# A decoder layer on one core: block 0's second gate projection in two column halves of the TensorE array

## The chip, the cores and the metric

One core of a Trainium2 chip runs the whole kernel. The metric is the device time of the program in microseconds (us), as a median over runs. All arithmetic is float32. A float32 matrix product of the program stands in the trace as two weight loads and two matmuls, so the trace counts twice as many instructions of each kind as the program has calls of `mm`.

## The reference, cut to what matters

One layer of a decoder works on 256 tokens of width 2048. The part around the change is the sparse attention branch and the gates that merge the two branches:

```
proj = h @ w_in                       # split in hq, hf, hi, hg, aq, ..., gate_a, gate_b
ya = hgrn2_branch(...) @ w_branch_a
yb = dsa_branch(aq, ...) @ w_branch_b
mix = (sigmoid(gate_a) * ya + sigmoid(gate_b) * yb) @ w_mix_out
h = layer_norm(ALPHA * h + mix)
```

Behind it come cross-attention into a memory of 256 rows and a retrieval step (PEER): each token chooses 128 of 16384 experts and reads one row of `peer_u` and one row of `peer_v` (8 KB each) for every one of them. `gate_b` is the product of all tokens of `h` with a 2048 x 2048 matrix; the change touches how that product is made for the first 128 tokens.

## The kernel before, in words

The 256 tokens are done in two blocks of 128 (`tb` 0 and 1). For each block, `trunk(tb)` runs all projections one after the other on TensorE (the `pe` program, in one fixed order), then the gathers of expert rows are issued by GpSimd (L716) once block 0's choices are made. Block 1's trunk runs while block 0's rows are gathered; block 1's rows come last.

**Weights** lie in HBM in units of 2048 x 256 (2 MB each). SyncE loads them in the order of use into a ring of three buffers (`RING = 3`, L524); the load of a unit waits until TensorE has done the unit that held the buffer before (`proj_done`).

**A unit on TensorE** is `unit(...)` (L729 to L753). It goes over the 16 slices `k` of the contraction. With `rows` true (tokens on the output's partitions) each `k` is one product: the 128 x 128 piece of the activations (`act_t`, features on partitions, tokens on columns) is the stationary operand, the 128 x 256 sub-matrix of the weights streams through, and 128 tokens x 256 columns add up in a PSUM bank. With `rows` false each `k` is two products of 128 moving columns. The line that issues all of these is L751. `xt` is the transposed input of the block.

**The order around the change.** `sparse_pair(tb, i)` works through this list, where "AQ" is the attention query and "GB" the second gate:

```
SPARSE = (("AQ", 0), ("AQ", 1), ("GB", 0), ("AQ", 2), ("GB", 1), ("AQ", 3), ("GB", 2), ("GB", 3))
```

Each entry has two units and is cut into four quarters (n = 0 to 3). A GB quarter is 8 of the 16 slices of one unit. Between quarters of block 0 the attention steps of the same block are put in:

```
first_block = {(1, 1): (keys_values, 0), (1, 3): (logits, 0), (2, 1): (turn_probs, 0), (2, 3): (attend, 0),
               (3, 1): (keys_values, 1), (3, 3): (logits, 1), (4, 1): (turn_probs, 1), (4, 3): (attend, 1),
               (5, 1): (keys_values, 2), (5, 3): (logits, 2), (6, 1): (turn_probs, 2), (6, 2): (attend, 2),
               (6, 3): (keys_values, 3), (7, 0): (logits, 3), (7, 2): (turn_probs, 3)}
```

keys_values is L916 and L922, logits is L935, turn_probs is the transposes of L830, attend is L953. Between logits and turn_probs VectorE and ScalarE make the softmax (L2029 to L2038; L2038 is its last operation, on which turn_probs waits). ScalarE evacuates each step's bank (L1269). After the list `unit_begun` (L765) and `unit_ended` (L772) start the next projection.

**Other products that the prediction uses.** `hg_updates` (L861) contracts over 64 tokens: the operands of its first products lie on partitions 0 to 63, those of the next on partitions 64 to 127, and the two groups write different banks. `spread_row` (L987) has products with one contraction row and 512 moving columns: the first two rows stand on one partition, the next two 64 partitions further (`VECTOR_AT`), each writing its own bank. L1088 is one product with 32 contraction rows, 16 stationary columns and 384 moving columns. L1249 adds gathered rows in products of 128 x 128 by 128 x 512.

Of the kernel before, what the change touches and what calls it, by code (L numbers as in the profile page):

```python
# [15 lines left out]
P = 128  # L16
# [3 lines left out]
KT = D // P  # L20
UN = 256
# [67 lines left out]
def sparse_unit(name, j):  # L89
    return U_AQ + 4 * j + 2 * (name == "GB")  # L90
# [83 lines left out]
def used_to(s):  # L174

    return s + 1 - summed_to(s)
# [97 lines left out]
def trunk_layer(nc, x_tok, x_cols, mem_cols, units, const, hits, rel_bias, lb_logits, hg_norm, ln2_cols, kv_g, ik_g, ik_b,  # L274
# [3 lines left out]
    with ExitStack() as ctx:  # L278
# [12 lines left out]
        def inside(region, at, n):  # L291
            return region[:, at:at + n]
# [33 lines left out]
        xt = R_X  # L326
# [10 lines left out]
        rows = [inside(rows_area, n * D, D) for n in range(SLOTS)] + [inside(w_ring, n * D, D) for n in range(2 * RING)] + [scores]  # L337
# [63 lines left out]
        def bank_free(s):  # L401

            for name in ("CK", "CV"):
                end = STEP[0, name, UPM - 1] + 1
                if end <= s < end + 4:
                    return end if s > end else end - 1
            return s - 3
# [22 lines left out]
        def weights(tb, u):  # L430

            if (tb, u) == APART:
                return w_apart
            return W_aside[ASIDE[tb, u]] if (tb, u) in ASIDE else W[RING_AT[tb, u] % RING]

        def tile_of(w, k):

            if w is w_apart:
                place, first = [piece for piece in w_apart if piece[1] <= k][-1]
                return place[:, (k - first) * UN:(k - first + 1) * UN]  # L440
            return w[:, k * UN:(k + 1) * UN]

        def weights_in(tb, u):

            if (tb, u) == APART:
                return apart_landed, 64
            if (tb, u) in ASIDE:
                return aside_landed[ASIDE[tb, u]], 16
            return w_landed[RING_AT[tb, u] % RING], 16 * (RING_AT[tb, u] // RING + 1)
# [276 lines left out]
        def _(pe):  # L726
            mm = nc.tensor.matmul

            def unit(tb, u, step, at, rows, act_t, width=P, halves=(0, 1), ks=range(KT), inputs=None, cols=UN):  # L729

                s = STEP[step]
                w, bank = weights(tb, u), PJ[s % 4]
                parts = 2 if not rows or width > P else 1
                for n in [n for n in halves if n < parts]:
                    if n == 0 and ks[0] == 0:
                        if (tb, u) != (0, U_CKV):
                            pe.wait_ge(*weights_in(tb, u))
                        if at == 0 and s >= 4:
                            pe.wait_ge(evac_done, bank_free(s))
                    for k in ks if n == halves[0] else range(KT):  # L740
                        if inputs and n == 0:
                            inputs(k)
                        if rows:
                            lhs = act_t[:, k * width + n * P:k * width + (n + 1) * P]
                            rhs = tile_of(w, k)[:, 0:cols]
                            first = at + n * UN
                        else:
                            lhs = tile_of(w, k)[:, n * P:(n + 1) * P]
                            rhs = act_t[:, k * width:(k + 1) * width]
                            first = at + n * width  # L750
                        ins = mm(bank[:, first:first + rhs.shape[1]], lhs, rhs, start=k == 0, stop=k == KT - 1)  # L751
                    if n == parts - 1 and k == KT - 1:
                        ins.then_inc(proj_done, 1)  # L753

# [21 lines left out]
            def pair(tb, u, step, rows, act_t, inputs=None):  # L776
                unit(tb, u, step, 0, rows, act_t, inputs=inputs)
                unit(tb, u + 1, step, UN, rows, act_t)
# [183 lines left out]
            def sparse_pair(tb, i):  # L962

                name, j = SPARSE[i]
                for n in range(4):
                    u, at, step = sparse_unit(name, j) + n // 2, n // 2 * UN, (tb, name, j)
                    if name == "GB":
                        unit(tb, u, step, at, True, xt, ks=range(n % 2 * KT // 2, (n % 2 + 1) * KT // 2))
                    else:
                        unit(tb, u, step, at, False, xt, halves=(n % 2,))  # L970
                    if tb == 0 and (i, n) in first_block:
                        act, g = first_block[i, n]
                        act(0, g)
                    elif tb == 1 and i:
                        (keys_values, logits, turn_probs, attend)[n](1, i - 1)
# [97 lines left out]
            def trunk(tb):  # L1073
# [44 lines left out]
                for i in range(len(SPARSE)):  # L1118
                    sparse_pair(tb, i)
# [111 lines left out]
            for s in range(SOON, TB * NE):  # L1231
                tb, e = divmod(s, NE)
# [5 lines left out]
                if not on_vector(s):  # L1238
                    n = used_to(s)
# [8 lines left out]
                    for c in range(4 if s < HALVED else 2):  # L1248
                        ins = mm(Y[c], diag[:, n % 4 * P:(n % 4 + 1) * P], rows[b][:, c * 512:(c + 1) * 512],  # L1249
                                 start=n == first_used[tb], stop=False, skip_group_check=True)  # L1250
# [1077 lines left out]
```

## Time and profile before

| what | value |
|---|---|
| median of 3 runs | 2970.11 us (2969.86 to 2970.15) |
| profiled execution, span from first to last instruction | 2966.0 us |
| profiled execution, time of its own beside the span | not listed; the span is 4.1 us under the median |
| TensorE matmuls busy | 2542.4 us (86%) |
| TensorE weight loads busy | 2099.9 us (71%) |
| VectorE busy | 1430.7 us (48%) |
| GpSimd busy | 833.1 us (28%) |
| ScalarE busy | 449.1 us (15%) |
| DMA moved | 1088.98 MB, mean 367 GB/s |

The busy time of a group of matmuls is the time in which at least one of them runs. The mean duration of one matmul is longer than its share of that, since matmuls are pipelined: the next begins before the end of the one before, and the ends are modelled. What one costs is therefore read from the distance between starts. In a timeline row that merges a run of matmuls, that is (length of the row minus the duration of the last one) / (count - 1).

### The profile page before, as it was taken

How to read it: one execution, taken by the hardware profiler on the slowest of the kernel's cores; microseconds unless marked ns; L12 is line 12 of the kernel's file. 1: busy time of each engine (PE TensorE's matmuls, PEld its weight loads, DVE VectorE, ACT ScalarE, POOL GpSimd, SP SyncE). 2: the span in 40 equal slices, each digit the busy share in tenths (PEclk: the TensorE clock that was granted, in tenths of full speed). 3: DMA queues.
4: the chain of work that ended last, by engine and by line, in shares of the span. 5: the costliest groups of instructions: out<-in, count | busy, mean ns of one | idle time of the engine just before them, and what ended most of it. 6: DMA issues, size and time to landing. Idle time of an engine off the chain costs nothing. (4 is left out here: it accounts for less than half of the span.)

```text
span 2966.0 us, 35344 instructions
## 1 busy us (share of the span) xinstructions
PE 2542.4 (86%) x14940; PEld 2099.9 (71%) x14940; DVE 1430.7 (48%) x1841; ACT 449.1 (15%) x981; POOL 833.1 (28%) x551
## 2 busy tenths in 40 slices
PE   8999999999999999999994997689798866665555
PEld 8999998998999899999984886578673322222212
DVE  0124401000241176775447665646658757556666
ACT  1221100121111012111100220011110112111111
POOL 1000000000000033233213433324245565655663
PEclk9999999999999999999997999889899888887887
DMA  8776488877848899999999999999999999999997
GB/s 341 272 296 233 172 327 305 296 298 279 307 168 345 308 373 425 422 405 424 425 425 420 414 422 423 423 409 423 412 374 422 421 422 422 421 421 422 421 422 327
DMA packets 125437, 1088.98 MB, mean 367 GB/s; under 512 B 13640, under 2 KB 20472, under 8 KB 27488
## 3 DMA queue, kind: packets, MB, share of 16 engines
q1 hardware_dynamic: 48448, 533.74, 45.6%
q0 software_dynamic: 76832, 552.99, 45.0%
q8 instruction: 118, 1.93, 0.3%
q14 instruction: 39, 0.32, 0.0%
HBM read 1077.23 MB, written 9.44 MB: 366 GB/s over the span
## 5 line engine op out<-in xcount | busy, mean ns | idle before, releaser
L751 PE MATMUL PS<-arena 128*128 128x128 f32 (+1 forms) x10624 | 1585.0, 311 | 35.7 <-DMA arena<-units 25.4
L751 PEld LDWEIGHTS PS<-arena 128*128 128x128 f32 x10624 | 1471.4, 193 | 136.5 <-DMA arena<-units 29.0
L1752 DVE CUSTOM_DVE_ANT_0 arena<-arena 128x2048 f32<-128x2048 f32 x256 | 586.8, 2292 | 303.8 <-DMA arena<-peer_u,arena 295.2
L1249 PE MATMUL PS<-arena 128*128 128x512 f32 x960 | 513.5, 693 | 244.0 <-DMA arena<-peer_v,arena 225.4
L716 POOL DMA_INDIRECT arena<-peer_u,arena x256 | 419.6, 1639 | 711.5 <-DVE arena L1752 378.9
L1249 PEld LDWEIGHTS PS<-arena 128*128 128x128 f32 x960 | 207.7, 224 | 550.1 <-issue 493.2
L716 POOL DMA_INDIRECT arena<-peer_v,arena x256 | 393.1, 1536 | 497.1 <-DVE arena L1762 157.1
L1762 DVE SCALAR_TENSOR_TENSOR arena<-arena 128x2048 f32<-128x2048 f32 x134 | 315.1, 2352 | 150.2 <-DMA arena<-peer_v,arena 147.3
L1269 ACT ACTIVATE arena<-PS 128x512 f32<-128x512 f32 (+3 forms) x154 | 79.4, 516 | 1131.4 <-PE PS L751 867.9
L784 PE MATMUL PS<-arena 128*128 128x128 f32 x1792 | 202.6, 275 | 3.4 <-DVE arena L1984 3.2
L784 PEld LDWEIGHTS PS<-arena 128*128 128x128 f32 x1792 | 201.3, 192 | 5.1 <-DVE arena L1984 3.6
L830 PE MATMUL PS<-arena 128*128 128x128 f32 x214 | 37.4, 309 | 101.2 <-DVE arena L2150 30.5
L1713 ACT ACTIVATE arena<-arena 128x128 f32<-128x128 f32 x122 | 49.0, 402 | 495.6 <-PE PS L1249 494.9
L830 PEld LDWEIGHTS PS<-arena 128*128 128x128 f32 x214 | 28.8, 159 | 109.0 <-issue 33.1
L683 POOL DMA_DIRECT2D arena<-ln_rows x2 | 1.3, 644 | 363.8 <-DVE arena L2150 363.8
L1973 DVE TENSOR_TENSOR arena<-arena 128x1024 f32<-128x1024 f32 x64 | 78.4, 1225 | 26.1 <-PE PS L784 16.6
L2029 DVE TENSOR_TENSOR arena<-PS,arena 128x512 f32<-128x512 f32 x12 | 8.3, 691 | 130.8 <-PE PS L935 112.3
L2045 DVE SCALAR_TENSOR_TENSOR arena<-arena 128x512 f32<-128x512 f32 x16 | 11.1, 692 | 117.0 <-ACT arena L1269 116.9
L673 POOL DMA_DIRECT2D rb_scratch<-arena x8 | 4.6, 569 | 216.6 <-ACT arena L1269 216.6
L2091 DVE TENSOR_REDUCE arena<-PS 128x1 f32<-128x256 f32 x8 | 3.4, 425 | 101.7 <-PE PS L1028 101.7
L1885 DVE TENSOR_TENSOR arena<-PS,arena 128x512 f32<-128x512 f32 x8 | 5.5, 692 | 96.5 <-ACT arena L1316 96.5
L1923 DVE TENSOR_TENSOR arena<-arena 128x512 f32<-128x512 f32 x8 | 5.5, 693 | 89.3 <-ACT arena L1269 89.2
(210 smaller groups left out, 1244.6 us busy)
## 6 DMA issues: line engine op xcount, KB each, us to landing
arena<-units SPq DMA_DIRECT2D x242, 2048.0 KB, 10.5
arena<-w_ukv SPq DMA_DIRECT2D x16, 512.0 KB, 12.0
arena<-ln_rows POOLq DMA_DIRECT2D x4, 1024.0 KB, 16.0
arena<-peer_u,arena POOLq DMA_INDIRECT x256, 24.0
arena<-peer_v,arena POOLq DMA_INDIRECT x256, 24.2
rb_scratch<-arena POOLq DMA_DIRECT2D x8, 384.0 KB, 9.2
arena<-rb_scratch SPq DMA_DIRECT2D x12, 256.0 KB, 11.1
arena<-units SPq DMA_DIRECT2D x8, 256.0 KB, 6.1
```

Of the source, the lines that this page charges most:

```text
L716: nc.gpsimd.indirect_dma_start(out=rows[b], out_offset=None, in_=peer_u if kind == "U" else peer_v, in_offset=bass.IndirectOffsetOnAxis(ap ...
L751: ins = mm(bank[:, first:first + rhs.shape[1]], lhs, rhs, start=k == 0, stop=k == KT - 1)
L784: ins = mm(bank[:, 0:P], lhs, rhs, start=start and k == 0, stop=k == KT // 2 - 1, skip_group_check=True)
L830: return nc.tensor.transpose(dst, src, ident)
L1249: ins = mm(Y[c], diag[:, n % 4 * P:(n % 4 + 1) * P], rows[b][:, c * 512:(c + 1) * 512], start=n == first_used[tb], stop=False, skip_group_ ...
L1269: mark(fn(dst, src, how, scale=scale), evac_done, evacuated(tb, name, j))
L1713: mark(fn(diag[:, n % 4 * P:(n % 4 + 1) * P], ident, ACT.Copy, scale=gh), diag_done, n)
L1752: mark(v.tensor_tensor_reduce(rows[b], rows[b], h_tok[tb], 1.0, 0.0, ALU.mult, ALU.add, dots[tb][:, e:e + 1]), dot_done, s + 1)
L1762: mark(v.scalar_tensor_tensor(sums[tb], rows[b], gates[tb][:, e:e + 1], sums[tb], ALU.mult, ALU.add), v_summed, summed_to(s))
L1973: mark(v.tensor_tensor(dst, a, b, how), w_summed, 4 * n + i + 1)
L2029: link(v.tensor_tensor(lg, B[2], biases, ALU.add))
L2045: link(v.scalar_tensor_tensor(cols, cols, ALPHA, yz[j % 2], ALU.mult, ALU.add))
```

## The change

In block 0 alone, each product of the second gate projection is issued as two: tokens 0 to 63 as stationary operand of 64 columns, writing partitions 0 to 63 of the bank, then tokens 64 to 127, writing partitions 64 to 127. Both stream the same 128 x 256 sub-matrix of the weights. Block 1 and all other projections are as before.

```diff
-            def unit(tb, u, step, at, rows, act_t, width=P, halves=(0, 1), ks=range(KT), inputs=None, cols=UN):
+            def unit(tb, u, step, at, rows, act_t, width=P, halves=(0, 1), ks=range(KT), inputs=None, cols=UN, token_halves=False):
...
-                        ins = mm(bank[:, first:first + rhs.shape[1]], lhs, rhs, start=k == 0, stop=k == KT - 1)
+                        if token_halves:
+                            for t in (0, 64):
+                                ins = mm(bank[t:t + 64, first:first + UN], lhs[:, t:t + 64], rhs, start=k == 0, stop=k == KT - 1)
+                        else:
+                            ins = mm(bank[:, first:first + rhs.shape[1]], lhs, rhs, start=k == 0, stop=k == KT - 1)
...
-                        unit(tb, u, step, at, True, xt, ks=range(n % 2 * KT // 2, (n % 2 + 1) * KT // 2))
+                        unit(tb, u, step, at, True, xt, ks=range(n % 2 * KT // 2, (n % 2 + 1) * KT // 2), token_halves=tb == 0)
```

## Rows read from the trace of the kernel before

**Rows 1.** The page: 40 slices of the span, TensorE, its clock, DMA.
```profile
PE   8999999999999999999994997689798866665555
PEclk9999999999999999999997999889899888887887
DMA  8776488877848899999999999999999999999997
```
**Rows 2.** Busy time by stretch; columns as in the first line.
```profile
core 0: us, PE busy (x) PEld busy (x) DVE busy (x) ACT busy (x) POOL busy (x), PEclk, DMA share, GB/s
560.00:690.00 130.00, 130.00 (x888) 122.11 (x887) 11.07 (x19) 31.91 (x63) 0.00 (x0) 1.00 0.75 275
690.00:1050.00 360.00, 357.80 (x2428) 335.10 (x2428) 78.67 (x114) 38.14 (x89) 3.65 (x6) 1.00 0.75 287
1050.00:1450.00 400.00, 389.42 (x3084) 376.81 (x3083) 272.07 (x503) 73.04 (x109) 126.85 (x68) 0.99 0.99 415
1450.00:2190.00 740.00, 599.68 (x3515) 538.34 (x3515) 428.01 (x395) 99.74 (x189) 238.47 (x144) 0.91 1.00 415
2190.00:2966.00 776.00, 519.33 (x978) 209.44 (x974) 519.31 (x591) 124.19 (x395) 447.41 (x301) 0.84 0.99 413
```
**Rows 3.** Waits of the SyncE queue, 520 to 1050 us: in total, times, longest.
```profile
SPq L524 <- PE PS L751: 359.8, 50, 13.9
```
**Rows 4.** Timeline of GpSimd, the first gather: start, length, what.
```profile
1061.40 2.31 POOL L716 DMA_INDIRECT arena<-peer_u,arena  x1 [155.55 <-DVE arena L1817]
```
**Rows 5.** Groups by line and shape, 560 to 690 us, matmuls and weight loads.
```profile
L751 PE MATMUL PS<-arena 128*128 128x256 f32 x256 | 56.9, 379 | 0.0
L751 PE MATMUL PS<-arena 128*128 128x128 f32 x453 | 51.6, 275 | 0.0
L751 PEld LDWEIGHTS PS<-arena 128*128 128x128 f32 x707 | 99.0, 191 | 6.3
```
**Rows 6.** Timeline, quarters of the gate with the attention steps between them.
```profile
586.05 6.78 PEld L751 LDWEIGHTS PS<-arena 128*128 128x128 f32 x32
586.16 7.07 PE L751 MATMUL PS<-arena 128*128 128x256 f32 x32
...
591.77 0.69 DVE L2038 TENSOR_TENSOR arena<-arena 128x512 f32<-128x512 f32 x1 [0.21 <-DVE arena L2036]
...
593.07 0.60 PE L830 MATMUL PS<-arena 128*128 128x128 f32 x4
...
661.20 3.62 PE L751 MATMUL PS<-arena 128*128 128x256 f32 x16
```
**Rows 7.** Timeline of TensorE: products with one contraction row; then full ones.
```profile
2188.98 1.99 PE L987 MATMUL PS<-arena 1*128 1x512 f32 x8 [0.53 <-ACT arena L1269]
...
2189.94 0.60 PE L987 MATMUL PS<-arena 1*128 1x512 f32 x2
...
2334.58 4.13 PE L1249 MATMUL PS<-arena 128*128 128x512 f32 x9
```
**Rows 8.** Timeline of TensorE and durations: products with 64 contraction rows.
```profile
111.21 0.61 PE L751 MATMUL PS<-arena 128*128 128x128 f32 x4
111.75 1.71 PE L861 MATMUL PS<-arena 64*128 64x128 f32 x16
113.39 0.70 PE L751 MATMUL PS<-arena 128*128 128x256 f32 x2
...
L861 PE MATMUL PS<-arena x16: 272/272/373, 111.7 to 113.2; 64*128 64x128 f32 x16
```
**Rows 9.** Timeline and durations: the product with 16 stationary columns, and its neighbours.
```profile
65.57 0.81 PE L751 MATMUL PS<-arena 128*128 128x256 f32 x3
66.31 0.81 PE L1088 MATMUL PS<-arena 32*16 32x384 f32 x2
67.06 0.55 PE L830 MATMUL PS<-arena 128*128 128x128 f32 x3
...
L1088 PE MATMUL PS<-arena x2: 481/486/491, 66.3 to 66.6; 32*16 32x384 f32 x2
...
66.31 0.10 PEld L1088 LDWEIGHTS PS<-arena 32*16 32x16 f32 x2 [0.33 <-issue]
```

## The prediction

> **What bounds the kernel now.** I read the page first, for the stage. In its 40 slices TensorE stands at 8 or 9 tenths up to slice 20, at full clock, while DMA stands at 7 or 8 tenths up to slice 14 and at 9 from there to the end [rows 1]. So the kernel has a first part that TensorE bounds and a second that memory traffic bounds. The table of busy time by stretch makes that sharp: from 560 to 690 us, where block 0's sparse pairs lie, a matmul runs in all of the 130.00 us, with the full clock and 275 GB/s; from 690 to 1050 us it is 357.80 of 360; from 1050 us on DMA is at 0.99 to 1.00 of its engines and moves 413 to 415 GB/s until the end [rows 2]. In the first part the weights are no limit: the queue of loads waits 359.8 us for TensorE between 520 and 1050 us [rows 3]. The first gather goes out at 1061.40 us after waiting for VectorE's choice, which waits for block 0's trunk [rows 4].
>
> From this follows how a time put into block 0's gate carries: TensorE hides it nowhere (130.00 of 130), the first gather and block 1's weight loads start later by as much, and behind them stands a stretch that moves a fixed number of bytes at a fixed rate. A microsecond there is a microsecond at the end, whichever its sign; only 2.2 us of idle TensorE time lie between 690 and 1050 us, so no more than that is absorbed.
>
> **The change, part by part.** The profiled execution has a span of 2966.0 us, 4.1 under the median of the runs; I make the sum on the span and add the 4.1.
>
> *What is there.* The gate has 8 units of 16 products, 128 products, each in two matmuls: the 256 matmuls of 256 columns from 560 to 690 us [rows 5] are exactly these. In a run of 32 the row is 7.07 us long, the last one lasts 0.379, so a start comes every (7.07 - 0.379) / 31 = 0.216 us [rows 6]. A product costs 0.432 us, all of them 256 x 0.216 = 55.3 us. The weight loads run beside them.
>
> *What becomes of it.* 256 matmuls become 512, of the same 256 moving columns. Narrower weights do not shorten a matmul: the one with 16 stationary columns still has 0.33 us from start to start for 384 columns, 0.00085 us each, where a full one has 0.216 / 256 = 0.00084 [rows 9]. So each half of the array has 256 matmuls of 0.216 us to do, 55.3 us, and everything hangs on whether the two halves work **at the same time**. No row has column halves. The nearest are the products that split the contraction rows. Those with one contraction row, on two partitions 64 apart, are eight matmuls of 512 columns in 1.99 us; one by one at the step of full ones, about (4.13 - 0.59) / 8 = 0.44 us, seven steps and a last one of 0.59 would take 3.7 us. The narrow look at 2189.94 us shows why: two of them start within 0.02 us of each other (together 0.60 us long, each 0.587) [rows 7]. With 64 contraction rows the 16 matmuls start over 1.71 - 0.27 = 1.44 us, where 15 steps of 0.112 and the first's extra 0.10 would be 1.78 [rows 8]; the program lets eight go on one half before eight on the other, and the overlap is that of the places where the queue reaches across. In the new order the halves alternate every two matmuls, which is within the four that it reached across for the one-row products. I take full overlap: 0 us. The bounds are 0 and + 55.3 us. A gain through the matmuls themselves would need fewer than 0.00084 us per column, which no row of any shape shows; it is left to a rival.
>
> The Trainium skill, TensorE: Matmul & The Clock Gate, Part 3, measured three column tiles at 2.38 times the speed of one after the other; by that ratio per tile an estimate for two is 1.6, and the sum would get 55.3 x (2 / 1.6 - 1) = 14 us more. No row here shows column tiles, and the row tiles here overlap fully.
>
> *Issue.* A product now takes four pairs of load and matmul. Pairs go out every 0.112 us in the stages with 128 moving columns (51.6 us for 453) [rows 5], 4 x 0.112 = 0.448 against 0.432: if that were a limit of issue, 128 x 0.016 = + 2.0 us. The one-row products put four pairs in 0.43 us, so I take 0 and keep 2.0 as a bound.
>
> *Entering and leaving the split array.* Each time the shape changes, the trace shows a bubble. At L861 the last full matmul started at 111.21 + 0.61 - 0.275 = 111.545, the first split one at 111.75: 0.205 instead of 0.112, + 0.09; that first one lasts 0.373 instead of 0.272, + 0.10 for a weight load that nothing hides; on the way out 0.20 instead of 0.11, + 0.09, and 0.32 instead of 0.216 between the first two full ones, + 0.10. In all 0.38 us for in and out [rows 8]. At L1088 with 16 columns it is 0.09 in, 0.01 for the short load, 0.09 out and 0.06 behind: 0.25 [rows 9]. With 64 columns the load in is between: 0.09 + 0.05 + 0.19 = 0.33. The quarters of the gate stand in ten runs: two each in GB 0 and GB 1, three each in GB 2 and GB 3, cut by transposes, attend, keys_values and logits, all of which use the full array. So 10 x 0.33 = **+ 3.3 us**, between 2.5 and 3.8.
>
> *What else could move.* Transposes wait for L2038, which ends at 592.46 while they start at 593.07 [rows 6]: 0.6 us of slack that a longer quarter only widens. The bank is complete when the last matmul of the upper half is; the lower half's last started before it. DMA queues issue the same loads in the same order. The 512 more instructions of TensorE (256 loads, 256 matmuls) need no DMA of data; in the 128-column stages the engine takes one every 0.056 us with no idle time [rows 5], and here one is due every 0.054.
>
> Sum: 2966.0 + 3.3 = 2969.3 us of span, with the 4.1 us **2973.4 us**.
>
> **The rivals.**
>
> *One half behind the other (slower).* If matmuls of two column halves cannot run together, each quarter takes twice its time: + 55.3 + 3.3 = 2970.1 + 58.6 = 3028.7 us. For it: both halves stream the same partitions, whereas every overlap in the trace is between different ones. If moreover the lower half's matmul went as a full-array one, each product would be two switches of 0.25 to 0.38 us more. It decides from the first product on, at 586 us.
>
> *Weight loads in the open (slower).* In the full array the loads lie under matmuls (a load row of 6.78 us beside the matmul row of 7.07) [rows 6]. If in the split array a load waited for the matmuls of the other half, each of the 256 steps of a half would grow by an unhidden load: 0.01 us at 16 columns, 0.10 at 128 [rows 8, 9], so 2.6 to 26 us; with 0.05 for 64 columns + 12.8, in all 2986 us. Against it: the one-row products have two loads and two matmuls every 0.43 us and no bubble. The Trainium skill (same page and Part, "What overlaps and what doesn't") says that a load overlaps with matmuls in flight only where the row group differs; column halves share theirs. By that rule this rival is what would happen; the trace disagrees for the full array, since there a load of the same row group lies under each matmul [rows 6].
>
> *Faster.* If a half-wide matmul of this kind cost less than 0.216 us after all, say half, quarters would take 3.5 us less per run of two; four runs end at transposes that have 0.6 us of slack, so about 4 x 0.6 + 8 x 1.7 = 16 us could be had, minus the 3.3: 2957 us.
>
> **How the numbers follow.** A measurement of this kernel can tell about 0.2%, 5.9 us. Full overlap has 0.70: the rows show the engine running split arrays side by side, and only the direction of the split is new. Its own range is 2970 to 2978 us (switches 2.5 to 3.8, issue 0 to 2.0, and some 2 us either way from how gathers fall later); 0.64 of it lies within 0.2%, 0.06 beyond. One behind the other has 0.15, loads in the open (or an overlap that is only partial) 0.10, both slower. Faster has 0.05. That makes faster 0.05, same 0.64, slower 0.31. Full overlap and open loads together hold less than 8 in 10 with certainty, so the range reaches to the serial case: 2969.5 to 3031 us.
>
> **What would show it.** Right: in the new trace the gate's groups are 512 matmuls of 128*64 by 256 columns whose busy time from 560 to 693 us stays near 57 us, two of them starting within 0.02 us; a run of two quarters is still about 7.1 us long; GpSimd's first gather is at about 1064.7 us. Wrong: runs of 14 us (serial), or steps of 0.25 to 0.3 us (open loads), or a first gather earlier than 1061. If the first gather is 3 us late and the end is not, the DMA part has absorbed it and the carrying over was wrong.

## The result, and the profile after

The changed kernel takes 2975.02 us (median of 20 runs, 2970.65 to 2980.07) against 2970.19 us (20 runs, 2967.06 to 2973.32) for the kernel before: a ratio of 1.0014 with a 95% interval of 1.0008 to 1.0020, which is 4.2 us more, between 2.4 and 5.9 (the medians themselves are 4.8 us apart). The kernel is slower by a difference that the runs resolve, and that is within the 0.2% of the prediction. The forecast was 2973.4 us, its range for full overlap 2970 to 2978 us; the whole range, up to 3031 us, also took in the serial case.

The span of the changed kernel's profiled execution and its 40 slices, to be held against [rows 1]:

```profile
span 2974.9 us, 35856 instructions
PE   8999999999999999999995997789698776665555
PEclk9999999999999999999997999889899988887887
DMA  8776488877848899999999999999999999999997
```

Its groups by line and shape from 560 to 695 us, and the timeline of TensorE in the first quarters of the gate and at the last attend; L753 is the new product, L755 the old one, L939, L834 and L957 are what L935, L830 and L953 were:

```profile
L753 PE MATMUL PS<-arena 128*64 128x256 f32 x512 | 57.5, 381 | 0.0
L755 PE MATMUL PS<-arena 128*128 128x128 f32 x468 | 53.2, 275 | 0.0
L753 PEld LDWEIGHTS PS<-arena 128*64 128x64 f32 x512 | 35.9, 137 | 18.7 <-issue 1.0
```

```profile
587.01 1.06 PE L939 MATMUL PS<-arena 128*128 128x128 f32 x8
588.00 7.13 PE L753 MATMUL PS<-arena 128*64 128x256 f32 x64
595.05 0.66 PE L834 MATMUL PS<-arena 128*128 128x128 f32 x4
595.64 7.13 PE L753 MATMUL PS<-arena 128*64 128x256 f32 x64
...
695.26 1.05 PE L957 MATMUL PS<-arena 128*128 128x128 f32 x8
```

The 512 narrow matmuls are busy for 57.5 us where the 256 full ones were for 56.9 [rows 5]. Two quarters of the gate, now 64 matmuls, last 7.13 us where 32 lasted 7.07 [rows 6]. The 0.2 us around the start of the first run show the reason, two matmuls at the same time. Behind them stand the weight loads of the whole run:

```profile
588.00 0.20 PEld L753 LDWEIGHTS PS<-arena 128*64 128x64 f32 x4
588.00 0.44 PE L753 MATMUL PS<-arena 128*64 128x256 f32 x2
```

```profile
588.00 6.67 PEld L753 LDWEIGHTS PS<-arena 128*64 128x64 f32 x64
```

Two matmuls, of which none lasts more than 0.43 us, take 0.44 us together. The time went to the edges of the runs instead. In the kernel before, the stage from the first logits to the last attend of block 0 is

```profile
585.26 1.06 PE L935 MATMUL PS<-arena 128*128 128x128 f32 x8
...
690.25 1.05 PE L953 MATMUL PS<-arena 128*128 128x128 f32 x8
```

690.25 - 585.26 = 104.99 us, now 695.26 - 587.01 = 108.25 us: **+3.26 us** for the ten runs. This difference of starts is called the stage below. Behind it the program is the same. The next two things of note there are one wait of TensorE for a weight load and the first gather:

```profile
714.77 7.17 PE L755 MATMUL PS<-arena 128*128 128x256 f32 x32 [0.32 <-DMA arena<-units]
```

```profile
1066.73 2.31 POOL L716 DMA_INDIRECT arena<-peer_u,arena  x1 [155.56 <-DVE arena L1821]
```

From the first logits to the first gather it is 1066.73 - 587.01 = 479.72 us, before 1061.40 - 585.26 = 476.14 [rows 4]: + 3.6 us. That is the stage and the 0.32 us of the wait. The first trace of the kernel before lacks this wait, but its second one (e9) has it, with 0.47 us, so it does not belong to the change. The profiled span grew by 8.9 us, more than the medians; 1.75 of that lie ahead of the first logits, where the programs do not differ, and 3.6 behind the first gather. Part of it is which executions were profiled. The time of a run is 1.9 us more than its span wherever both are listed, so the profiled execution before took about 2967.9 us (an estimate from its span of 2966.0), 2.3 under the median of 20, and that of the changed kernel took 2976.84, 1.8 above its median. Experiment e9 is about the stretch behind the gather.

### The profile page after: what moved, and what is told of

Same layout as the page of the kernel before. It is cut to its first block and busy times, and to the rows that moved or that the text cites. A ratio compares the mean times of both kernels' runs of the same rounds, so it can differ in the third digit from the quotient of the medians.

```text
span 2974.9 us, 35856 instructions
## 1 busy us (share of the span) xinstructions
PE 2551.9 (86%) x15196; PEld 2094.1 (70%) x15196; DVE 1430.7 (48%) x1841; ACT 449.0 (15%) x981; POOL 829.9 (28%) x551
## 3 DMA queue, kind: packets, MB, share of 16 engines
q1 hardware_dynamic: 48448, 533.74, 45.5%
## 5 line engine op out<-in xcount | busy, mean ns | idle before, releaser
L755 PE MATMUL PS<-arena 128*128 128x128 f32 (+1 forms) x10368 | 1529.2, 309 | 35.7 <-DMA arena<-units 27.2
L755 PEld LDWEIGHTS PS<-arena 128*128 128x128 f32 x10368 | 1425.0, 193 | 129.9 <-DMA arena<-units 30.6
L1253 PEld LDWEIGHTS PS<-arena 128*128 128x128 f32 x960 | 206.4, 223 | 550.4 <-issue 501.6
L788 PEld LDWEIGHTS PS<-arena 128*128 128x128 f32 x1792 | 202.8, 193 | 5.1 <-DVE arena L1988 3.6
L834 PE MATMUL PS<-arena 128*128 128x128 f32 x214 | 38.8, 317 | 99.4 <-DVE arena L2154 26.8
L834 PEld LDWEIGHTS PS<-arena 128*128 128x128 f32 x214 | 29.1, 163 | 108.3 <-issue 37.3
L753 PE MATMUL PS<-arena 128*64 128x256 f32 x512 | 57.5, 381 | 0.0
```

Source lines behind the costliest of these rows:

```text
L753: ins = mm(bank[t:t + 64, first:first + UN], lhs[:, t:t + 64], rhs, start=k == 0, stop=k == KT - 1)
L788: ins = mm(bank[:, 0:P], lhs, rhs, start=start and k == 0, stop=k == KT // 2 - 1, skip_group_check=True)
L834: return nc.tensor.transpose(dst, src, ident)
```

## The experiments

**Theory.** The two halves stream side by side, the array's division costs about 0.33 us for each time it is entered and left, and TensorE's time in this stage comes out at the end one to one. **Rivals**: the split products themselves cost something; the engine takes only so many instructions in a time; the switches are nearly free and the difference arises later. All edits are against the changed kernel.

### e1: more switches, fewer split products

```diff
-                        if token_halves:
+                        if token_halves and k % 2 == 0:
```

> Slices k of the contraction alternate: even ones split in column halves, odd ones full. So there are 64 stretches of the split array instead of ten, and half as many split products. Theory (halves run side by side, each entry and exit costs about 0.33 us, and TensorE's time in this stage is carried to the end one to one): 64 x 0.33 = 21 us over the kernel before, about 2991 us; from the first logits to the last attend of block 0, 105.0 us before, now 126. Rival A (the switches are nearly free and the extra time of the changed kernel belongs to the split products or to later chance): half of the 4.8 us or less, about 2972 us. Rival B (the time put in is partly absorbed before or in the memory-bound part): stage 126 us, but the end less than 15 us later.

Measured: 2991.89 us; ratio to the kernel before 1.0076 (1.0059 to 1.0093), so + 22.6 us (17.5 to 27.6). The timeline of TensorE, with the last attend and GpSimd's first gather:

```profile
586.71 1.06 PE L939 MATMUL PS<-arena 128*128 128x128 f32 x8
587.70 0.65 PE L753 MATMUL PS<-arena 128*64 128x256 f32 x4
588.28 0.70 PE L755 MATMUL PS<-arena 128*128 128x256 f32 x2
588.91 0.65 PE L753 MATMUL PS<-arena 128*64 128x256 f32 x4
...
713.97 1.05 PE L957 MATMUL PS<-arena 128*128 128x128 f32 x8
```

```profile
1085.45 2.31 POOL L716 DMA_INDIRECT arena<-peer_u,arena  x1 [155.55 <-DVE arena L1821]
```

From one split product to the next it is 588.91 - 587.70 = 1.21 us; two products without switches take 4 x 0.216 = 0.864. The rest, 0.35 us, is one way in and out. The stage is 127.26 us, + 22.27, which over 64 stretches is 0.348 us each; ten stretches of the changed kernel gave 0.326. The difference fits that four of those ten end at transposes, whose weight load is shorter (a mean of 0.141 us at L834 against 0.192 at L755 in the changed kernel) and leaves less in the open: their row grows from 0.60 [rows 6] to 0.66 us, that of the attend from 1.05 to 1.16. Half the split products with six times the switches cost seven times as much: rival A falls. From first logits to first gather it is 498.74 us, + 22.6, again with one wait of 0.32 us for a weight load in it. The end moved by 22.6 us, at least 17.5, where rival B had less than 15: it falls too.

### e2: the halves in turn

```diff
-                            for t in (0, 64):
-                                ins = mm(bank[t:t + 64, first:first + UN], lhs[:, t:t + 64], rhs, start=k == 0, stop=k == KT - 1)
+                            if k % 8 == 0:
+                                for t in (0, 64):
+                                    for kk in range(k, k + 8):
+                                        ins = mm(bank[t:t + 64, first:first + UN], act_t[:, kk * width + t:kk * width + t + 64],
+                                                 tile_of(w, kk)[:, 0:cols], start=kk == 0, stop=kk == KT - 1)
```

> The same split products in another order: in each quarter the eight products of the lower half (16 matmuls) come first, then the eight of the upper half. Theory (two halves work side by side only as far as the queue reaches across, some three or four matmuls, as at L861): per quarter 32 matmul steps of 0.216 us less about 3.5 at each of the 22 changes of half, so 94 us in the gate in place of 55.3, about +39 us, with the ten switches +42 us: about 3012 us. Rival A (the order makes no difference, since the queue reaches over 16 matmuls): +3.3 us, about 2974 us. Rival B (halves overlap only when they alternate from product to product, nothing at the boundaries): +55 + 3.3, about 3029 us. It also shows whether a large time in this stage is carried to the end one to one.

Measured: 3011.63 us; ratio 1.0137 (1.0120 to 1.0153), + 40.7 us (35.7 to 45.5). Timeline and group:

```profile
586.74 1.06 PE L942 MATMUL PS<-arena 128*128 128x128 f32 x8
587.73 11.61 PE L755 MATMUL PS<-arena 128*64 128x256 f32 x64
...
732.44 1.05 PE L960 MATMUL PS<-arena 128*128 128x128 f32 x8
```

```profile
L755 PE MATMUL PS<-arena 128*64 128x256 f32 x512 | 94.9, 382 | 0.0
```

The same 64 matmuls as in the changed kernel last 11.61 us instead of 7.13, and all 512 are busy for 94.9 us where 94 were expected. One by one the 64 would take 0.27 us for the first (a step and the 0.05 of its load in the open), 62 x 0.216 and 0.38 for the last, 14.0 us; 2.4 us or 11 steps were saved at three changes of half, 3.7 steps each. The same reckoning at L861 gives (1.78 - 1.44) / 0.112 = 3 [rows 8]. The first change comes when the program has issued sixteen matmuls of the lower half. The busy time of the gate's line L755 up to three moments shows what happens there; the first count in brackets is that of the matmuls begun:

```profile
587.70:590.30 2.60, 2.57 (x12) 1.70 (x13) 1.00 0.96 265
587.70:590.50 2.80, 2.77 (x14) 1.82 (x16) 1.00 0.97 275
587.70:590.70 3.00, 2.97 (x16) 2.00 (x18) 1.00 0.93 268
```

Twelve begin one by one, and from the thirteenth on two begin in each step. A half by itself begins one in a step, so the first matmul of the upper half begins beside the thirteenth of the lower half, ahead of three that stand before it in the program. In this order the two halves overlap over four matmuls only: rivals A and B both fall. The stage (145.70, counted from 586.74; + 40.7 us) comes out at the end in full.

### e6: two products of one half, then two of the other

The edit is that of e2 with 2 in the place of 8.

> As the changed kernel, but in groups of two products: four matmuls of the lower half, then four of the upper half, and so on. Theory (the queue reaches over three or four matmuls): full or nearly full overlap, the gate within 0 to 8 us of the changed kernel, 2975 to 2983 us; the two streams are offset by up to a few steps at the start. Rival A (deep queue): exactly as the changed kernel. Rival B (reach of two matmuls): about half the overlap lost, +28 us.

Measured: 2975.21 us; ratio 1.0015 (1.0005 to 1.0025).

```profile
586.39 7.18 PE L755 MATMUL PS<-arena 128*64 128x256 f32 x64
```

The run is 0.05 us longer than in the changed kernel, the stage 108.76 us, + 0.5 against the changed kernel: four matmuls of one half in a row are still within reach.

### e3: four quarters of 32 tokens

```diff
-                            for t in (0, 64):
-                                ins = mm(bank[t:t + 64, first:first + UN], lhs[:, t:t + 64], rhs, start=k == 0, stop=k == KT - 1)
+                            for t in range(0, P, 32):
+                                ins = mm(bank[t:t + 32, first:first + UN], lhs[:, t:t + 32], rhs, start=k == 0, stop=k == KT - 1)
```

> Four products per sub-matrix, 32 tokens in each column quarter: 8 loads and 8 matmuls in each 0.432 us, one instruction every 0.027 us. Theory (all parts of the array stream side by side and only the switches cost; the shorter load, 32 columns, leaves about 0.03 us in the open on entry): ten switches of 0.30 to 0.33 us, +3 us, about 2973 to 2974 us. Rival A (the engine takes one instruction every 0.056 us): 16 x 0.056 = 0.90 us per product, +59 us, about 3032 us. Rival B (the queue reaches across four matmuls only, so the fourth quarter is late): 0.5 to 0.6 us per product, +10 to 20 us.

Measured: 2974.92 us; ratio 1.0010 (1.0000 to 1.0019), + 3.0 us.

```profile
586.88 7.11 PE L753 MATMUL PS<-arena 128*32 128x256 f32 x128
```

The start of the same run (up to 587.00 us):

```profile
586.88 0.42 PE L753 MATMUL PS<-arena 128*32 128x256 f32 x4
```

Four times the matmuls of the kernel before in 7.11 us: 256 loads and matmuls, one every 0.028 us. No limit of issue shows at this rate, and rival A falls. Four matmuls begin together (0.42 us in all, each at least 0.38). Since a quarter by itself begins one in a step, there is one for each quarter. The fourth of them is the seventh in the program's order, but only three of the six before it are still waiting, the second matmuls of the other quarters. So rival B falls with its way of counting. In e2, here and in the one-row products [rows 7] a matmul began ahead of three waiting ones; that this is the rule, and that more would not do, is argued from these cases and was not tested by itself. The stage is 108.12 us, + 3.13, a little under the halves' 3.26, as the shorter load in the open would have it. The first gather of this trace is 5.4 us later after the first logits than in the kernel before, because 2.0 us of waits for weight loads fall in between (0.44 at 713.64 us, 1.58 at 772.50); the total, + 3.0 us over ten runs, lies nearer to the stage.

### e5: the attention query split in place of the gate

```diff
-                                ins = mm(bank[t:t + 64, first:first + UN], lhs[:, t:t + 64], rhs, start=k == 0, stop=k == KT - 1)
+                                ins = mm(bank[t:t + 64, first:first + rhs.shape[1]], lhs[:, t:t + 64], rhs, start=k == 0, stop=k == KT - 1)
...
-                        unit(tb, u, step, at, True, xt, ks=range(n % 2 * KT // 2, (n % 2 + 1) * KT // 2), token_halves=tb == 0)
+                        unit(tb, u, step, at, True, xt, ks=range(n % 2 * KT // 2, (n % 2 + 1) * KT // 2))
...
-                        unit(tb, u, step, at, False, xt, halves=(n % 2,))
+                        unit(tb, u, step, at, False, xt, halves=(n % 2,), token_halves=tb == 0)
```

> The gate is full as before; instead block 0's attention query (AQ) is split in column halves of 64: its products have 128 moving columns, so that four loads and four matmuls are due in each 0.224 us, one instruction every 0.028 us; six stretches of the split array. Theory (no limit of issue at 0.056 us, halves side by side, switches alone cost): 6 x 0.33 = +2.0 us, about 2972 us. Rival (the engine takes one instruction per 0.056 us): 256 products x 0.22 us = +57 us, about 3029 us.

Measured: 2971.12 us; ratio 1.0000 (0.9991 to 1.0010). The sum in the expectation is + 2.0. The split also brought something that I had not counted:

```profile
553.64 21.18 PE L753 MATMUL PS<-arena 128*64 128x128 f32 x384
```

384 matmuls are 192 steps of the two halves, in 21.18 us; less 0.27 for the last matmul and 0.05 for the first this is 0.1092 us a step, while the full array has (7.31 - 0.275) / 63 = 0.1117 on the same 128 moving columns (a row of 64 in the kernel before, 7.31 us long). Over 512 steps that is 1.3 us back, against 6 x 0.33 = 2.0 for the switches. Together that makes + 0.7. It agrees with the trace (the last AQ and gate work ends 0.8 us later, counted from the matmul ahead of the first AQ) and is below what the total can tell. The rival of + 57 us falls.

### e4: block 1's gate as well

```diff
-                        unit(tb, u, step, at, True, xt, ks=range(n % 2 * KT // 2, (n % 2 + 1) * KT // 2), token_halves=tb == 0)
+                        unit(tb, u, step, at, True, xt, ks=range(n % 2 * KT // 2, (n % 2 + 1) * KT // 2), token_halves=True)
```

> Block 1's gate is split as well. There the attention steps stand after every quarter, so 16 more stretches of the split array, 16 x 0.33 = 5.3 us more of TensorE time, in a part in which memory traffic is at 0.99 of its engines. Theory (TensorE's time is covered there by the traffic): within 1 us of the changed kernel, about 2975 us; block 1's stage shows about 5 us more of TensorE time or less idle time, and the end doesn't. Rival (the part is bound by TensorE as well, at 0.97 busy from 1050 to 1450 us): +5.3 us over the changed kernel, about 2980 us.

Measured: 2975.01 us; ratio 1.0011 (1.0002 to 1.0020), the same as the changed kernel. Two quarters of block 1's gate with the keys_values products between them, first in the changed kernel, then in e4:

```profile
1644.17 3.62 PE L755 MATMUL PS<-arena 128*128 128x256 f32 x16
...
1651.08 3.62 PE L755 MATMUL PS<-arena 128*128 128x256 f32 x16
```

```profile
1640.21 3.67 PE L753 MATMUL PS<-arena 128*64 128x256 f32 x32
...
1647.47 3.67 PE L753 MATMUL PS<-arena 128*64 128x256 f32 x32
```

From start to start it is 7.26 us instead of 6.91: the same 0.35 us for one way in and out, in a stretch where DMA moves 413 GB/s in both kernels (1050 to 2190 us). TensorE's busy time over that whole stretch says nothing here: it is 997.2 us in e4 and 992.4 in the changed kernel, but the two traces of the kernel before have 989.1 and 996.4. The end does not move: the rival's 2980 us would be a ratio of 1.0032, above the interval. In block 1 the edit costs TensorE the same and the end does not show it, as expected for a part that memory traffic bounds. The totals alone would allow some 3 us of it.

### e7: the lower half alone

```diff
-                            for t in (0, 64):
+                            for t in (0,):
```

> Left out: the gate's products of tokens 64 to 127 of block 0; half of the split matmuls are gone (256 remain, all in the lower half). Theory (the halves run side by side, so the upper one costs no time): the stage from the first logits to the last attend of block 0 stays within 0.3 us of the changed kernel's 109.0 us, and the total within the noise of it, about 2974 to 2975 us, still above the kernel before although half of the gate is missing. Rival (the two streams slow one another a little): the step from start to start falls from 0.216 to 0.213 us, up to 0.7 us less.

The kernel leaves out half of one gate's products, so its output is not the layer's. Measured: 2974.26 us; ratio 1.0010 (1.0001 to 1.0020).

```profile
586.21 7.12 PE L753 MATMUL PS<-arena 128*64 128x256 f32 x32
```

With half of the matmuls gone the run is 7.12 instead of 7.13 us, the stage 108.18 us in place of 108.25 (to the last attend's last matmul 0.8 more each, the 109.0 of the expectation). A step stays at 0.216 us, so the rival's 0.213 falls. The upper half costs 0.07 us in all; the price is the division of the array, not the work in it.

### e8: halves and quarters mixed

```diff
-                            for t in (0, 64):
-                                ins = mm(bank[t:t + 64, first:first + UN], lhs[:, t:t + 64], rhs, start=k == 0, stop=k == KT - 1)
+                            span = 64 if k % 2 == 0 else 32
+                            for t in range(0, P, span):
+                                ins = mm(bank[t:t + span, first:first + UN], lhs[:, t:t + span], rhs, start=k == 0, stop=k == KT - 1)
```

> Even slices in two halves of 64 tokens, odd ones in four quarters of 32. Between them lie 118 changes of width inside the ten stretches, none of them to or from the full array. Theory (any change of the array's division lets it run empty, about 0.09 us plus a short load in the open, 0.03 to 0.05): 118 x 0.13 to 0.14 = +16 us over the changed kernel, 2990 us. Rival (the price is that of the full array's entry and exit, divisions among themselves are free): as the changed kernel, 2974 to 2975 us.

Measured: 2993.42 us; ratio 1.0070 (1.0053 to 1.0087), + 20.8 us (15.7 to 25.8).

```profile
588.78 9.28 PE L754 MATMUL PS<-arena 128*64 128x256 f32 x96
...
712.99 1.05 PE L958 MATMUL PS<-arena 128*128 128x128 f32 x8
```

Two quarters of the gate last 9.28 us, 2.15 more for 15 changes, with the full array outside only. The stage is 712.99 - 587.79 = 125.20 us, 16.95 over the changed kernel, and over 118 changes 0.144 us each. The price belongs to every change of division, also between two divided forms.

### e9: the kernel before once more

> The kernel before, unchanged, for a second trace of it: how much the time from the first gather to the end differs from run to run without any change. Theory (what the changed kernel has beyond the 3.3 us of its stage is such a difference): 1904.6 us in the first trace, and 2 us or more away from it here. Rival (the changed order of things costs a few us behind the stage as well): within 0.5 us of 1904.6.

A single execution of 2970.94 us: its span is 2969.0 us in place of 2966.0, with the first logits at 586.94 us in place of 585.26. From the first gather (1063.54) to the end it is 1905.5 us, 0.9 away from the first trace's 1904.6: between what the two theories said, so this run settles nothing by itself. All other traces have the same work behind the gather, but for e4. With the full gate this stretch is 1902.2 (e5), 1904.6 and 1905.5 us (the kernel before); with the split gate it is 1904.6 (e1), 1906.3 (e4), 1906.5 (e6), 1907.1 (e2), 1907.4 (e7), 1907.8 (e8), 1908.2 (the changed kernel) and 1909.1 (e3). It does not grow with the delay: e1 and e2, with seven and twelve times that of the changed kernel, do not lie higher. But the split kernels lie some 3 us higher on average, so a small price behind the gather can't be excluded from the traces. The totals over many runs lean against one of that size: where the trace has 3.1 to 3.8 us for the stage (the changed kernel, e3, e4, e6, e7), the ratios to the kernel before come to 4.2, 3.0, 3.3, 4.5 and 3.0 us.

## Why the prediction was right

- **Carrying over.** The step held at three sizes: stages of + 22.3, + 40.7 and + 20.2 us came out as + 22.6, + 40.7 and + 20.8 us, each known to about 5 us. The first gather shows the same more sharply: less the waits for a weight load on the way (0.32 us in e1, 0.58 in e2), it moved against the first logits by 22.3 us in e1 and 40.7 in e2, where it stands at 1104.17 us. e4 shows the other side, the same work in block 1 without effect. Behind it stands what the table by stretch had [rows 2].
- **Overlap: + 0 taken between bounds of 0 and 55.3 us.** Right. The one-row products showed two matmuls side by side that stand four apart in the program [rows 7], and e2 and e6 show the same reach for column halves. That what holds for a split of rows holds for one of columns was a bet, and the prediction said so with its 0.70 and with a range that went up to the serial case. The serial rival is ruled out for this order, and e2 shows how near it lies: the same products in another order cost 37 us more.
- **Issue: + 0 taken, + 2.0 allowed.** Right, but for a reason that does not stand. The prediction says that the one-row products put four pairs of load and matmul in 0.43 us. They put two: eight matmuls in 1.99 us, which begin in four steps of two [rows 7], as the prediction itself has it under the rival of open loads. None of the rows shows a pair more often than every 0.112 us, so here the 0 was luck as much as reading. What supports it is e3, with an instruction every 0.028 us.
- **Loads in the open.** In the run of 6.67 us of loads beside 7.13 us of matmuls they lie under the matmuls, and the step of 0.216 us is that of the full array. The Trainium skill (TensorE: Matmul & The Clock Gate, Part 3, "What overlaps and what doesn't") lets a load overlap only across row groups; here both halves share all rows, and the trace disagrees: after the first load of a run none is exposed.
- **Entering and leaving: 10 x 0.33 = 3.3 us.** Measured 3.26 on the stage. The value between the two neighbours [rows 8, 9] was the right one, and the count of ten runs as well. The parts can be read one by one. From the first logits to the gate it is 0.99 us instead of 0.90, + 0.09 on the way in. From there to the transposes it is 7.05 instead of 6.91, + 0.14 for the first load and the way out. Behind that the first full load is in the open, + 0.06 at transposes and + 0.10 or 0.11 elsewhere. These are the prediction's 0.09, 0.05, 0.09 and 0.10. The Trainium skill (TensorEngine Tiling (Array Packing), Key Properties) says that a change of tiling mode drains the engine; e1 and e8 agree, with 0.35 us for in and out, and 0.14 us between halves and quarters.
- **What the sum lacks.** 2973.4 against 2975.0, and + 4.2 us by the ratio with 2.4 to 5.9: the 3.3 lies inside the interval. The 1.6 us left between forecast and median are not assigned; that they are scatter of the memory-bound part is likely, since e3, e4 and e7 come to 3.0 to 3.3 us, and not shown. The forecast of the first gather (1064.7 us) missed the 1066.7 by 1.75 us that lie ahead of the first logits (the unchanged kernel has 1.68 of them in e9) and by the 0.32 us of the wait for a weight load.

## What to carry to other kernels

Splitting the stationary operand in column halves brought nothing for products of 256 moving columns that fill the array: both halves need the same number of moving columns, and each change of the array's division cost 0.14 to 0.17 us. Where a split might be of use (narrow outputs, not tried here), interleave the parts finely: four matmuls of one half in a row still ran beside the other half (e6), sixteen mostly did not (e2). And keep all of the split work in one run rather than around small full-array steps. A price of a few us can be read from the neighbouring forms in a trace before anything is built; a run of the same products with many more switches makes it measurable.

## What the runs showed of the hardware that was not expected

A matmul for one part of the array can begin ahead of three earlier ones that wait for another part: e2 shows it for column halves, e3 for quarters.

Split in halves, matmuls of 128 moving columns start in each half every 0.1092 us instead of 0.1117 (e5). Their weight load lasts 0.137 us in the place of 0.192; that this is the cause was not tested. It is the one gain of the split here, 1.3 us in 512 steps; it was not tried in a longer run without full-array steps between.
